# Stride of the split weight halves in SBUF, from 4224 to 4352 bytes, in a two-model transformer kernel in fp32r

## The edit

The distance between neighbouring halves in `whi` and in `wlo` grows from 1056 to 1088 elements, from 4224 to 4352 bytes. A half still uses up to 1024 of them. 4224 is 16.5 times 256 and 4352 is 17 times 256.

```diff
 NSLOT = 4
 NHALF = 4
 NHALF_MOE = 6
-HALF = 1056
+HALF = 1088
 ACT_LINE = 32
 WEIGHT_LINE = 96
```

## The computation

```python
def swiglu(h, w_gate, w_up, w_down):
    return (jax.nn.silu(h @ w_gate) * (h @ w_up)) @ w_down

def moe_swiglu(h, w_router, b_router, w_gate, w_up, w_down):
    ...
    for e in range(N_EXPERTS):
        out = out + combine[:, e:e + 1] * swiglu(t, w_gate[e], w_up[e], w_down[e])
    return out.reshape(B, S, D)
```

## The kernel as it stood

| | |
|---|---|
| time, median of 3 | 2116.0 us (2115.36 to 2121.69) |
| profiled execution, its own time | 2121.69 us |
| its span | 2119.9 us, granted clock 0.991 |
| TensorE busy | 2078.0 us, 98% |
| weight loads of TensorE | 1835.0 us, 87% |
| VectorE busy | 1776.2 us, 84% |
| ScalarE busy | 1366.2 us, 64% |
| chain that ended last | TensorE 81%, VectorE 13%, ScalarE 4% |
| the chain's largest lines | `L2084` (expert matmuls) 45%, `L505` (dense matmuls) 35%, `L1429` (low parts, VectorE) 3%, `L1041` (high parts, ScalarE) 1% |
| HBM read | 571.75 MB |

### Profiler output for the unedited kernel

How to read it: one execution, slowest core, us unless ns; L and a number is a source line. 1 busy time by engine, 2 the same in 40 slices (tenths; PEclk the granted TensorE clock), 3 DMA queues, 4 the chain that set the end, 5 groups by cost and what they waited for, 6 DMA issues and landing times.

```text
span 2119.9 us, 31094 instructions
## 1 busy us (share of the span) xinstructions
PE 2078.0 (98%) x12662; PEld 1835.0 (87%) x12662; DVE 1776.2 (84%) x2301; ACT 1366.2 (64%) x1929; POOL 2.6 (0%) x17
## 2 busy tenths in 40 slices
PE   9999999999999999999999999999999999999998
PEld 8889999889998889999888888888888888888886
DVE  6788885778887977777978998898988889898987
ACT  4655544655546665446667777777777777777775
POOL 0000000000000000000000000000000000000000
PEclk9999999999999999999999999999999999999999
DMA  5358783348783328785328999899999999899994
GB/s 196 140 192 290 246 307 113 142 176 282 250 307 141 128 71 319 259 285 208 113 93 339 363 361 353 344 356 371 358 354 346 356 368 358 349 346 359 368 362 180
DMA packets 89427, 574.87 MB, mean 271 GB/s; under 512 B 10048, under 2 KB 10048, under 8 KB 31040
## 3 DMA queue, kind: packets, MB, share of 16 engines
q1 hardware_dynamic: 87984, 566.89, 72.0%
q0 software_dynamic: 288, 3.15, 0.4%
q10 hardware_dynamic: 1008, 2.79, 0.4%
HBM read 571.75 MB, written 1.05 MB: 270 GB/s over the span
## 4 chain that ended last, share of the span: by engine, by line
PE 81%; DVE 13%; ACT 4%; issue 1%; DMA 1%; DVEq 0%; SPq 0%; ACTq 0%
PE bank L2084 45%; PE bank L505 35%; DVE wlo L1429 3%; DVE arena L1831 2%; PE bank L2142 1%; DVE RSTD L1497 1%; ACT whi L1041 1%; DMA ring<-in_w_in 0%; DVE XC L1462 0%; DVE RSTD L1454 0%; DMA xT<-in_xT 0%; DVE arena L1565 0%; ACT arena L1327 0%; DVE XC L1506 0%; ACT HH L1096 0%
## 5 line engine op out<-in xcount | busy, mean ns | idle before, releaser
L1429 DVE TENSOR_TENSOR wlo<-ring,whi 128x1024 fp32r<-128x1024 f32 (+1 forms) x766 | 869.9, 1174 | 100.5 <-ACT whi L1041 95.5
L1041 ACT ACTIVATE whi<-ring 128x1024 fp32r<-128x1024 f32 (+1 forms) x766 | 757.2, 1021 | 156.0 <-PE bank L505 72.1
L505 PE MATMUL bank<-HH,whi 128*128 128x256 f32 x1536 | 432.2, 281 | 6.2 <-DVE wlo L1429 4.3
L505 PE MATMUL bank<-HH,wlo 128*128 128x256 f32 x1536 | 425.5, 277 | 0.0
L505 PE MATMUL bank<-HL,whi 128*128 128x256 f32 x1536 | 425.4, 277 | 0.0
L505 PEld LDWEIGHTS bank<-HH,whi 128*128 128x128 f32 x1536 | 288.5, 188 | 11.6 <-DVE wlo L1429 5.1
L505 PEld LDWEIGHTS bank<-HL,whi 128*128 128x128 f32 x1536 | 288.8, 188 | 0.9 <-issue 0.5
L505 PEld LDWEIGHTS bank<-HH,wlo 128*128 128x128 f32 x1536 | 288.5, 188 | 0.0
L1429 DVE TENSOR_TENSOR extra_lo<-ring,extra_hi 128x1024 fp32r<-128x1024 f32 x224 | 264.2, 1219 | 14.7 <-ACT extra_hi L1041 14.4
L1041 ACT ACTIVATE extra_hi<-ring 128x1024 fp32r<-128x1024 f32 x224 | 229.8, 1061 | 41.5 <-PE bank L2084 41.5
L2084 PE MATMUL bank<-whi,xg 128*128 128x512 f32 x672 | 220.9, 397 | 0.0
(11 more groups left out here) (294 smaller groups left out, 3498.3 us busy)
## 6 DMA issues: line engine op xcount, KB each, us to landing
ring<-in_moe_gate SPq DMA_DIRECT2D x112, 1024.0 KB, 5.3
ring<-in_moe_up SPq DMA_DIRECT2D x112, 1024.0 KB, 6.7
ring<-in_moe_down SPq DMA_DIRECT2D x112, 1024.0 KB, 5.6
side<-in_w_ada SPq DMA_DIRECT2D x96, 512.0 KB, 4.3
ring<-in_w_up SPq DMA_DIRECT2D x44, 1024.0 KB, 4.9
ring<-in_w_in SPq DMA_DIRECT2D x32, 1024.0 KB, 5.2
ring<-in_w_down SPq DMA_DIRECT2D x32, 704.0 KB, 5.7
ring<-in_ffn_gu SPq DMA_DIRECT2D x22, 1024.0 KB, 4.9
```

The costliest lines, as they stand in the source:

```text
L505: return pe.matmul(out, lhsT, rhs, start=start, stop=stop, skip_group_check=True)
L1041: a.activation(hi, part, ACT.Copy).then_inc(*made.up(("hi", n, i)))
L1429: v.tensor_tensor(lo, part, hi.bitcast(F32), ALU.subtract).then_inc(*done.up(("lo", n, i)))
```

## Measured

New time over old: 1.0054, so slower.

| | before | after |
|---|---|---|
| time, median of 4 | 2116.07 us (2115.36 to 2121.69) | 2130.11 us (2125.1 to 2131.87) |
| ratio over more executions than these four, 95% interval | | 1.0054 [1.0033, 1.0075] |
| profiled execution, its own time / span | 2121.69 / 2119.9 us | 2127.84 / 2126.0 us |
| start of the first expert matmul on a split half, from the span's start | 1121.04 us | 1130.26 us |
| first to last expert matmul on split halves | 987.58 us | 984.75 us |

The change made the kernel slower, by about half a per cent. The profiled executions show 6.1 us of the difference: that of before is the slowest of its four, that of after stands between the fastest and the median of its own. The loss lies wholly in the dense stages, 9.2 us in this pair; the expert stage is 2.8 us shorter, and what follows it 0.3 us.

What follows compares the result with a forecast made beforehand. The prediction took TensorE to bound the kernel. From 2116.0 us it took 2.3 us for the expert stage, with zero for splits and dense stages, giving about 2113.7 us, range 2107 to 2121 us.

Steps and rivals of the forecast that it cites:

- TensorE bounds the kernel: Whole kernel: TensorE busy for 98% of the span and 81% of the chain that ended last, against 13% for VectorE.
- the splits gain nothing: VectorE's and ScalarE's splits into whi and wlo: times no higher than for control halves at residue 96, so worth nothing.
- a loss of 3 us on ScalarE: ScalarE's splits: 4 ns more on half of 662 splits could lose 3 us, off the path.
- the gain in the expert stage: Expert-stage matmuls: some 0.02 us for each of 224 halves at residue 224, 4.5 us; at even odds, 2.3 us.
- the dense stages get zero: Dense stages, halves read as 256-column matmuls: no step visible between halves, so no gain or loss.
- the way to the other side: Expert stage: reads and writes meet more often, 0.03 us on each of 336 halves, about 2126 us; slower by over 0.3%: 0.11.
- The extra halves: Expert stage: further halves, all at residue 96 already before the change, taken as control for split and matmul times.

## Looking back

### Why the prediction was wrong

**The main cause.** A half is up to 1024 columns of split weights, kept in one of four places that are used in turn. The dense matmuls of 256 columns on such halves run in one of two rhythms, 113.3 or 117.8 ns from start to start, at the same granted clock of 1.00 and with no idle time. After a wait TensorE often begins in the slow one. With a stride of 4224 bytes the halves lay in turn at residues 96 and 224 modulo 256, and where TensorE went from a half at 224 to one at 96 the slow rhythm ended: 11 of 11 times in the three feed-forward parts of the kernel before. With a stride of 4352 bytes all lie at 96, and it ended at none of 162 boundaries, so it lasts for whole stages: 4483 slow steps in place of 1121. At 4.4 ns each the 3362 more are 15 us. With only the odd halves moved back by 128 bytes, stride and all else as changed, the kernel took 2115.2 us against 2114.8 us for the kernel before in the same comparison; with all halves at 224 it took 2140.5 us. The step is what ends the slow rhythm, but it does not always suffice: with the even halves at 224 in place of the odd ones it ended at 14 of 21 such steps, and the kernel took 2116.1 us. What in the chip holds the rhythm is not shown.

**The sum.** In the profiled pair the dense part grew by 9.2 us and not by 15. The two traces hold the same matmuls in the same order, so the difference can be taken matmul by matmul. The 256-column matmuls on split halves took 15.0 us more. Steps in which one of the two traces was at 1.2 GHz in place of 2.4 (34.1 us ahead of the first expert matmul before, 20.5 us after, all between the long runs of dense matmuls) took 5.0 us less, and all others 0.7 us less. The expert part gave back 2.8 us and what follows it 0.3, which leaves 6.1 us between the spans. The medians are 14.0 us apart and the ratio over more executions, 1.0054, is 11.4 us; 15.0 less 2.8 lies between. The traced execution of before had a mean granted clock of 0.991, that of after 0.995, its other eight 0.992 to 0.996; in which rhythm the executions without a trace ran is not known.

**Right: TensorE bounds the kernel, and the splits gain nothing.** TensorE was busy for 98% of the span before and after. VectorE's split of 1024 columns went from 1218 to 1220 ns, ScalarE's stayed at 1057 ns. The prediction also named a loss of 3 us on ScalarE, off the path and not in its sum: its 4 ns on half of 662 splits are 1.3 us, and no such loss came.

**Right in kind, the size by two errors that cancel: the gain in the expert stage.** The prediction read from three matmuls that a half at 224 costs some 0.02 us there, 4.5 us over 224 halves, and put 2.3 us into its sum, at even odds that the start address is the cause. The stage gained 2.8 us. The address is the cause: with the odd halves back at 224 the stage took 987.6 us as before, and with them back in the dense stages alone 984.8 us. But the cost was nearer 0.014 us. Six matmuls on a half fell from 1397.7 to 1381.4 ns for half 1 and from 1389.5 to 1377.2 ns for half 3, 3.2 us over 112 halves of each, of which the other halves took back some 0.3. That 2.3 is near 2.8 is luck: the reading was too large and the doubt unneeded. With all four halves at 224 the stage took 9.0 us more than with all at 96. With the change kept to the expert stage alone, the kernel took 2113.1 us, ratio to the kernel before 0.999 [0.998, 0.9999].

**Wrong: "the dense stages get zero".** This is the step that failed: they lost 15.0 us on their 256-column matmuls. The prediction rested on one dense stretch, at 150 to 160 us, where TensorE was in its fast rhythm; it found no difference between halves at 96 and at 224, and concluded that the start address does nothing there. In a given rhythm that is true: even and odd halves both take 113.3 or both 117.8 ns a matmul. But the address acts on the change between the rhythms. The trace held the sign of it: a microsecond ahead of that stretch, at 148.16 to 148.87 us, six matmuls took 0.71 us (118 ns each), and the five behind them 0.57 us (114 ns each). That 1121 of the steps were slow, after a wait and mostly for two halves, could be read before the change, and so could that in the feed-forward parts this ended at the same kind of boundary each time.

**Wrong: the way to the other side.** As the one way to a slower result, the prediction named reads and writes that meet more often when all halves start alike, 0.03 us on each of 336 expert halves, 2126 us. That this is near the measured 2130.1 us is luck: the expert stage, which it was about, became 2.8 us faster. The extra halves of that stage, which start at 96, were a good control for it and answered this. They were no control for the dense stages: there are no extra halves in them, and the 256-column matmuls take the halves as stationary operands, loaded anew for each matmul, while in the expert stage they are the moving operand. A control stands only for its own use of the operand.

### What to carry to other kernels

Before calling an address change free, list start-to-start times of the costliest kind of matmul over whole stages, and not in one window: two sharp values at one granted clock mean a rhythm that something begins and something ends, and both must be asked of a layout. A mean duration that moved by only 3 ns of 277 went with 15 us over six thousand matmuls. Here one stage wanted all halves at one residue and the others wanted them in turn, and a start chosen per stage, inside the same place, was the fastest of the layouts tried.

### What the runs showed of the hardware

- A stream of 256-column matmuls in fp32r, each with a weight load of its own and without a wait, ran at 113.3 or 117.8 ns a matmul, lasting over hundreds of matmuls. The Trainium skill, "TensorE: Matmul & The Clock Gate", section "Wait — 56ns, not 53.3ns?", gives N divided by 2.4 GHz plus about 2.5 ns from start to start of matmuls back to back; for 256 columns that is an estimate of 109.2 ns. The traces differ from it, by 4 ns in one rhythm and by 9 ns in the other.
- In the three feed-forward parts of all seven traces (before, after and five experiments) the slow rhythm ended, without a wait, at 54 of 63 steps from a half at residue 224 modulo 256 to one at 96 (in one kernel only `whi` made the step), at 0 of 49 steps from 96 to 224 (the same kernel among them), and at 0 of 350 boundaries without a step. Where `whi` lay at 224 and `wlo` at 96 within one half, going from one to the other did not end it in 58 cases. What in the chip holds the rhythm is open: the traces do not show which read is late. The Trainium skill, "SBUF — State Buffer", section "Who interferes with whom", gives TensorE two read ports, for the moving operand and for weight loads, which are independent, and says that TensorE never waits on anyone. By that rule the writes of ScalarE and VectorE into the halves would not be what slows it; no run here shows whether they are. The runs show that where the weights start decides whether TensorE leaves a rhythm that is 4% slower, and do not show through what.
- As moving operand of 512 columns, a half at residue 224 cost more than one at 96: six matmuls on half 3 took 1400 ns where all four halves lay at 224, and 1377 ns where all lay at 96.
